# The last quarter of an MLP's down projection in seven products instead of eight, with two products kept in PSUM over all quarters

## The chip, the cores and the metric

The kernel runs on one core of a Trainium2 chip. The metric is the device time of one execution in microseconds; lower is better. The kernel before takes 1614.15 us (median of 3 runs, 1614.03 to 1615.59).

## The reference

Two layers of a decoder trunk, 512 tokens, model width 1024. Each layer mixes three branches (a short convolution, gated linear attention, sliding-window attention), and ends with an MLP of hidden width 4096, where the change acts:

```python
u = rms_norm(x, norm1_w[l])
proj = u @ w_in[l]
...
x = x + mixed @ w_o[l]
h = rms_norm(x, norm2_w[l])
x = x + jnp.square(jax.nn.relu(h @ w_up[l])) @ w_down[l]
```

## The kernel before

All large products are made in a split form: each float32 operand is divided into a high and a low part, and a product is three matmuls (high-high, low-high, high-low). A "unit" is a piece of weights that ScalarE (high part) and VectorE (low part) split ahead of TensorE, at most four units deep: a word such as `+dn51` in a list of an engine's work is the split of unit dn51. The hidden width is taken in four quarters of 1024: eight units of `w_up` (24 matmuls each), then the down projection of that quarter. In quarters 0 to 2 the 512 x 1024 by 1024 x 1024 product is cut 2 x 2 and made by Strassen's scheme (the variant with seven products; two units of 12 matmuls per product). For it VectorE forms sums of hidden blocks (`su`, `df`) and of weight blocks (`ta` to `td`), and takes each result tile out of PSUM (`rs`), four of the seven products into running sums in SBUF and three scaled into x. Quarter 3 is a plain product (`db`, `da`: eight units of 24 matmuls), beside which the running sums are folded into x (`fo`). Each engine works through its list in the written order.

Of the kernel before, what the change touches and what calls it, by code (L numbers as in the profile page):

```python
# [22 lines left out]
for _name, _n in SIZES.items():  # L23
# [6 lines left out]
SPLIT = 4  # L30
AHEAD = 3
TOKEN_KINDS = ("kva", "sq", "gv", "gr", "wa", "wb", "db", "da")
PRODUCTS = 7
PRODUCT = (0, 4, 5, 2, 3, 1, 6)
PLACE = [PRODUCT.index(i) for i in range(PRODUCTS)]
# [4 lines left out]
         for kind in ("gate", "br") for i in range(4)]  # L40
W_O = [f"{kind}{i}" for kind in ("wa", "wb") for i in range(4)]
MLP = [u for q in range(QUARTERS) for u in [f"up{8 * q + i}" for i in range(8)]
       + ([f"dn{14 * q + i}" for i in range(PRODUCTS * PAIRS)] if q < QUARTERS - 1 else
          [f"{half}{i}" for half in ("db", "da") for i in range(4)])]
# [40 lines left out]
dn30 dn31 dn32 dn33 dn34 dn35 dn36 dn37 dn38 dn39 dn40 dn41 up24 up25 up26 up27 up28 up29 up30 up31 db0 db1 db2 db3  # L85
da0.01 UT4 UT5 UT6 UT7 da0.23 da1 da2 da3""".split()
# [3 lines left out]
hh1 rl3 hh2 hh3 +up7 dh0 +dn0 rl4 hh4 sh0 rl5 +dn1 hh5 sh1 +dn2 rl6 hh6 rl7 +dn3 sh2 +dn4 sh3 +dn5 hh7 +dn6 +dn7 +dn8  # L90
+dn9 +dn10 +dn11 +dn12 +dn13 +up8 +up9 +up10 +up11 +up12 rl8 hh8 +up13 rl9 hh9 +up14 rl10 hh10 rl11 hh11 +up15 dh1
+dn14 rl12 hh12 +dn15 rl13 hh13 sh4 +dn16 rl14 sh5 hh14 sh6 rl15 +dn17 +dn18 sh7 hh15 +dn19 +dn20 +dn21 +dn22 +dn23
+dn24 +dn25 +dn26 +dn27 +up16 +up17 +up18 +up19 +up20 rl16 hh16 +up21 rl17 hh17 +up22 rl18 hh18 rl19 +up23 hh19 dh2
rl20 +dn28 hh20 sh8 rl21 +dn29 hh21 sh9 rl22 +dn30 hh22 sh10 rl23 +dn31 hh23 +dn32 sh11 +dn33 +dn34 +dn35 +dn36 +dn37
+dn38 +dn39 +dn40 +dn41 +up24 +up25 +up26 +up27 +up28 rl24 hh24 +up29 rl25 hh25 +up30 rl26 hh26 rl27 +up31 hh27 rl28
+db0 hh28 rl29 +db1 hh29 rl30 +db2 hh30 rl31 +db3 hh31 +da0 +da1 +da2 +da3 UT4 UT5 UT6 UT7 +gq0 +gq1 +gk0""".split()
# [6 lines left out]
su5 sl4 hl13 +dn16 su6 sl5 hl14 sl6 su7 +dn17 +dn18 rs14 rs15 +dn19 sl7 +dn20 rs16 rs17 td2 +dn21 td3 +dn22 rs18 rs19
+dn23 +dn24 rs20 rs21 tc2 +dn25 hl15 tc3 +dn26 rs22 rs23 +dn27 +up16 rs24 +up17 rs25 +up18 rs26 rs27 +up19 ta4 +up20
hl16 ta5 +up21 hl17 +up22 hl18 df2 +up23 hl19 dl2 su8 +dn28 tb4 sl8 hl20 su9 +dn29 tb5 sl9 su10 +dn30 hl21 hl22 sl10
su11 +dn31 +dn32 rs28 rs29 +dn33 sl11 +dn34 rs30 rs31 td4 +dn35 td5 +dn36 rs32 rs33 +dn37 +dn38 rs34 rs35 +dn39 hl23
# [54 lines left out]
for _l in range(DEPTH):  # L161
# [11 lines left out]
    add_fills(_l, [f"V{k}" for k in range(KT)])  # L173
# [4 lines left out]
X_TILES = [(_t, _half) for _half in (1, 0) for _t in range(TT)]  # L178
X_RIGHT = TT
# [21 lines left out]
def hybrid_trunk(nc, x, positions, params, w_in, gla_wa2, w_branch, w_o, w_up, w_down, norms, consts, gmask, out):  # L201
# [3 lines left out]
    with ctx:  # L205
# [59 lines left out]
        hq = [at("hidden_last_hi", 56, [KT, SEQ], f32r), at("hidden_last_lo", 48, [KT, SEQ], f32r)]  # L265
# [5 lines left out]
        gsum = [at(f"product_sums{i}", (80, 82, 92, 94)[i], [2, SEQ]) for i in range(4)]  # L271
# [47 lines left out]
        def sem(name):  # L319
# [17 lines left out]
         diff_ready, b12_summed, b11_summed, b21_summed, b22_summed, angle_ready, sines_ready) = map(sem, """  # L337
# [6 lines left out]
         diff_ready b12_summed b11_summed b21_summed b22_summed angle_ready sines_ready""".split())  # L344
# [32 lines left out]
        def raw_view(u):  # L377
# [3 lines left out]
            if kind in ("da", "db"):  # L381
                return down[i % 2][:, :, i // 2, SEQ * (kind == "db"):SEQ * (kind == "db") + SEQ]
# [107 lines left out]
        def _(pe):  # L490
# [34 lines left out]
            def token_unit(l, u, left_h, left_l, tiles=range(TT), ready=None, ready_at=None):  # L525
# [3 lines left out]
                h, lo = wh_rows[unit_at(l, u) % SPLIT], wl_rows[unit_at(l, u) % SPLIT]  # L529
# [74 lines left out]
            for l in range(DEPTH):  # L604
# [151 lines left out]
                for step in PE_LATE:  # L756
# [10 lines left out]
                    elif kind in ("db", "da"):  # L767
                        token_unit(l, word, hq[0], hq[1], pieces, hid_ready, lambda k: 8 * ((l + 1) * QUARTERS - 1) + k + 1)
# [5 lines left out]
        def _(act):  # L774
# [10 lines left out]
            def split_high(l, u):  # L785

                if u.startswith("dn"):
                    number = step_of(u)[1]
                    q, i, pair = number // 14, PRODUCT[number % 14 // 2], number % 2
                    if i in (0, 1, 5):  # L790
                        act.wait_ge(down_full[pair], (l * QUARTERS + q + 1) * 32)
                    else:
                        act.wait_ge({2: b11_summed, 3: b22_summed, 4: b12_summed, 6: b21_summed}[i],
                                    2 * (l * (QUARTERS - 1) + q) + pair + 1)
                elif u[0] == "d":
                    act.wait_ge(down_full[step_of(u)[1] % 2], (l + 1) * QUARTERS * 32)
# [36 lines left out]
            for l in range(DEPTH):  # L833
# [124 lines left out]
                for word in ACT_LATE:  # L958
# [37 lines left out]
        def _(dve):  # L996
# [104 lines left out]
            for l in range(DEPTH):  # L1101
# [410 lines left out]
```

## Time and profile before

| what | value |
|---|---|
| median of 3 runs | 1614.15 us |
| the profiled execution: its own time | 1614.83 us |
| its span | 1613.0 us |
| TensorE matmul, busy | 1586.1 us (98%) |
| VectorE, busy | 1011.3 us (63%) |
| ScalarE, busy | 723.2 us (45%) |
| mean granted TensorE clock | 0.996 |
| share of TensorE in the chain that ended last | 97% |

The span is the time between the first and the last event of the profiled execution. Busy time is the sum of the instructions of an engine; of a pipelined matmul it says less than the distance between the starts of two of them. The chain is followed back from the last instruction, at each step to what released it.

### The profile page before, as it was taken

How to read it: one execution, taken by the hardware profiler on the slowest of the kernel's cores; microseconds unless marked ns; L12 is line 12 of the kernel's file. 1: busy time of each engine (PE TensorE's matmuls, PEld its weight loads, DVE VectorE, ACT ScalarE, POOL GpSimd, SP SyncE). 2: the span in 40 equal slices, each digit the busy share in tenths (PEclk: the TensorE clock that was granted, in tenths of full speed). 3: DMA queues.
4: the chain of work that ended last, by engine and by line, in shares of the span. 5: the costliest groups of instructions: out<-in, count | busy, mean ns of one | idle time of the engine just before them, and what ended most of it. 6: DMA issues, size and time to landing. Idle time of an engine off the chain costs nothing.

```text
span 1613.0 us, 21047 instructions
## 1 busy us (share of the span) xinstructions
PE 1586.1 (98%) x7536; PEld 1302.6 (81%) x7536; DVE 1011.3 (63%) x1428; ACT 723.2 (45%) x1106; POOL 0.2 (0%) x4
## 2 busy tenths in 40 slices
PE   5999999999999999999999999999999999999999
PEld 4877778888888888888887877788888888888887
DVE  3576775445646969696346667745554578686952
ACT  4446563222336455544335475523233373636350
POOL 0000000000000000000000000000000000000000
PEclk9999999999999999999999999999999999999999
DMA  4331123223352141415022212223333514141301
GB/s 148 105 105 53 57 75 105 79 78 105 105 209 79 52 157 52 157 40 174 1 73 85 79 53 79 79 79 103 106 104 105 183 53 153 57 150 60 139 18 52
DMA packets 107574, 151.11 MB, mean 94 GB/s; under 512 B 4912, under 2 KB 81232, under 8 KB 107472
## 3 DMA queue, kind: packets, MB, share of 16 engines
q1 hardware_dynamic: 107040, 149.69, 27.9%
q8 instruction: 60, 0.98, 0.3%
q14 instruction: 42, 0.34, 0.1%
q10 hardware_dynamic: 432, 0.08, 0.0%
HBM read 147.67 MB, written 2.10 MB: 93 GB/s over the span
## 4 chain that ended last, share of the span: by engine, by line
PE 97%; ACT 1%; SPq 1%; DVE 1%; DMA 0%; DVEq 0%; ACTq 0%; issue 0%
PE acc L519 19%; PE acc L520 19%; PE acc L521 19%; PE acc L541 7%; PE acc L543 7%; PE acc L542 7%; PE acc L572 5%; PE acc L571 5%; PE acc L570 5%; PE bank L708 1%; PE bank L727 1%; PE bank L587 1%; PE bank L719 1%; PE bank L666 1%; PE bank L680 0%; DMA raw<-in_w_in_dram 0%
## 5 line engine op out<-in xcount | busy, mean ns | idle before, releaser
L519 PE MATMUL acc<-uh,wh 128*128 128x512 f32 x1152 | 453.3, 393 | 7.1 <-DVEq L1032 7.0
L521 PE MATMUL acc<-uh,wl 128*128 128x512 f32 x1152 | 449.1, 390 | 0.0
L520 PE MATMUL acc<-ul,wh 128*128 128x512 f32 x1152 | 449.0, 390 | 0.0
L519 PEld LDWEIGHTS acc<-uh,wh 128*128 128x128 f32 x1152 | 216.6, 188 | 58.0 <-DVE wl L1015 7.4
L804 ACT ACTIVATE wh<-raw 128x1024 fp32r<-128x1024 f32 x144 | 152.5, 1060 | 238.9 <-PE acc L521 147.3
L521 PEld LDWEIGHTS acc<-uh,wl 128*128 128x128 f32 x1152 | 216.5, 188 | 45.6
L520 PEld LDWEIGHTS acc<-ul,wh 128*128 128x128 f32 x1152 | 216.8, 188 | 43.8
L1015 DVE TENSOR_TENSOR wl<-raw,wh 128x1024 fp32r<-128x1024 f32 x144 | 176.4, 1225 | 89.3 <-ACT wh L804 77.9
L804 ACT ACTIVATE wh_rows<-raw_down 128x1024 fp32r<-128x1024 f32 x100 | 106.2, 1062 | 133.9 <-PE acc L572 35.5
L1015 DVE TENSOR_TENSOR wl_rows<-raw_down,wh_rows 128x1024 fp32r<-128x1024 f32 x100 | 122.5, 1225 | 58.6 <-ACT wh_rows L804 51.3
L1041 DVE TENSOR_TENSOR gate_tanh<-acc,rsqrt_rows 128x512 f32<-128x512 f32 x48 | 33.2, 691 | 116.2 <-PE acc L521 116.0
L541 PE MATMUL acc<-wh_rows,uh 128*128 128x512 f32 (+1 forms) x256 | 97.5, 381 | 6.8 <-DVE swa_qk_tokens L1129 6.4
L952 ACT ACTIVATE gate_tanh<-gate_tanh 128x512 f32<-128x512 f32 x40 | 25.3, 633 | 171.7 <-DVEq L1042 171.7
L543 PE MATMUL acc<-wl_rows,uh 128*128 128x512 f32 (+1 forms) x256 | 94.3, 368 | 0.0
L542 PE MATMUL acc<-wh_rows,ul 128*128 128x512 f32 (+1 forms) x256 | 94.3, 368 | 0.0
L804 ACT ACTIVATE wh_rows<-raw_branch 128x1024 fp32r<-128x1024 f32 x40 | 42.3, 1059 | 76.0 <-PE acc L543 65.7
L519 PE MATMUL acc<-yh,wh 128*128 128x512 f32 x192 | 74.7, 389 | 0.0
L520 PE MATMUL acc<-yl,wh 128*128 128x512 f32 x192 | 74.7, 389 | 0.0
L521 PE MATMUL acc<-yh,wl 128*128 128x512 f32 x192 | 74.7, 389 | 0.0
L1015 DVE TENSOR_TENSOR wl_rows<-raw_branch,wh_rows 128x1024 fp32r<-128x1024 f32 x40 | 49.0, 1224 | 31.2 <-ACT wh_rows L804 29.2
L1015 DVE TENSOR_TENSOR wl<-raw_branch,wh 128x512 fp32r<-128x512 f32 x48 | 33.3, 693 | 50.0 <-ACT wh L804 49.5
L541 PEld LDWEIGHTS acc<-wh_rows,uh 128*128 128x128 f32 x256 | 48.7, 190 | 18.7 <-DVE swa_qk_tokens L1129 7.3
(223 smaller groups left out, 2452.9 us busy)
## 6 DMA issues: line engine op xcount, KB each, us to landing
raw<-in_w_in_dram SPq DMA_DIRECT2D x40, 1024.0 KB, 5.2
raw<-in_w_up_dram SPq DMA_DIRECT2D x32, 1024.0 KB, 5.9
raw_down<-in_w_down_dram SPq DMA_DIRECT2D x32, 1024.0 KB, 8.2
raw_branch<-in_w_in_dram SPq DMA_DIRECT2D x12, 1024.0 KB, 5.0
raw_branch<-in_w_branch_dram SPq DMA_DIRECT2D x12, 1024.0 KB, 5.0
raw_branch<-in_w_o_dram SPq DMA_DIRECT2D x8, 1024.0 KB, 5.1
x_tokens<-in_x_dram SPq DMA_DIRECT2D x4, 512.0 KB, 5.6
raw_kv<-in_w_in_dram SPq DMA_DIRECT2D x4, 512.0 KB, 3.7
```

The lines of the kernel that those rows point to most:

```text
L519: nc.tensor.matmul(a[:], wh[slot][:, k, :], right_h, start=at_k == 0, stop=False)
L520: nc.tensor.matmul(a[:], wh[slot][:, k, :], right_l, start=False, stop=False)
L521: last = nc.tensor.matmul(a[:], wl[slot][:, k, :], right_h, start=False, stop=at_k == n - 1)
L541: nc.tensor.matmul(to, left_h[:, k, s], h[:, row, 0:cols], start=k == 0, stop=False)
L542: nc.tensor.matmul(to, left_l[:, k, s], h[:, row, 0:cols], start=False, stop=False)
L543: last = nc.tensor.matmul(to, left_h[:, k, s], lo[:, row, 0:cols], start=False, stop=k == KT - 1)
L570: nc.tensor.matmul(to[:], left[0], h[:, row, :], start=k == 0, stop=False)
L571: nc.tensor.matmul(to[:], left[1], h[:, row, :], start=False, stop=False)
L572: last = nc.tensor.matmul(to[:], left[0], lo[:, row, :], start=False, stop=k == BK - 1)
L804: nc.scalar.activation(split_view(True, u, l), raw_view(u), ACT.Copy).then_inc(hi_done, 1)
L1015: V.tensor_tensor(split_view(False, u, l), raw_view(u), split_view(True, u, l).bitcast(f32), ALU.subtract).then_inc(lo_done, 1)
L1041: V.tensor_tensor(gt[:, i % 4, :], a[:], rs[:], ALU.mult).then_inc(free, 1)
```

## The change

Quarter 3 is made by the seven products too, so the units `db` and `da` become `dn42` to `dn55`. Products 0 and 4 (the first two in order, "places" 0 and 1) are no longer taken out of PSUM in each quarter: they are accumulated over all four quarters in the four PSUM banks that the attention uses earlier, and read once, in quarter 3. Of the running sums in SBUF one is left (product 2, in quarter 3 also product 0); every other product is scaled straight into all the blocks of x that need it, each quarter. The seven products come in the order 0, 4, 5, 2, 3, 1, 6 as before. In quarter 3 VectorE's operations for a result tile are: place 0 one sum and one into x; place 1 two into x; place 2 one; place 3 one sum and three into x; place 4 two; places 5 and 6 one each. The diff, cut to its core (the counts of quarters in semaphore waits and the modulus of the weight slots follow from it):

```diff
-TOKEN_KINDS = ("kva", "sq", "gv", "gr", "wa", "wb", "db", "da")
+TOKEN_KINDS = ("kva", "sq", "gv", "gr", "wa", "wb")
 PRODUCTS = 7
 PRODUCT = (0, 4, 5, 2, 3, 1, 6)
+HELD = (0, 4)
 PLACE = [PRODUCT.index(i) for i in range(PRODUCTS)]
...
-       + ([f"dn{14 * q + i}" for i in range(PRODUCTS * PAIRS)] if q < QUARTERS - 1 else
-          [f"{half}{i}" for half in ("db", "da") for i in range(4)])]
+       + [f"dn{14 * q + i}" for i in range(PRODUCTS * PAIRS)]]
...
-tc4 tc5 rs36 +dn40 rs37 +dn41 +up24 rs38 +up25 rs39 fo0 +up26 rs40 +up27 rs41 fo1 fo2 fo3 +up28 hl24 fo4 fo5 +up29
-hl25 fo6 fo7 +up30 hl26 +up31 hl27 +db0 hl28 +db1 hl29 +db2 hl30 +db3 hl31 +da0 +da1 +da2 ry0 ry1 ry2 ry3 +da3 UT4 UT5
-UT6 UT7 +gq0 +gq1 +gk0 rz0 rz1 rz2 rz3""".split()
++up26 rs40 rs41 +up27 ta6 +up28 hl24 ta7 +up29 hl25 +up30 hl26 df3 +up31 hl27 dl3 +dn42 tb6 su12 hl28 +dn43 tb7 su13
+sl12 hl29 su14 +dn44 sl13 sl14 hl30 +dn45 su15 +dn46 td6 +dn47 sl15 +dn48 rs42 rs43 +dn49 rs44 rs45 td7 +dn50 rs46
+rs47 hl31 rs48 +dn51 rs49 +dn52 tc6 +dn53 rs50 rs51 tc7 +dn54 UT4 +dn55 UT5 UT6 +gq0 UT7 +gq1 +gk0 rs52 rs53 rs54 rs55""".split()
...
-        if _i % 2 == 0:
-            _even = (_i // 14 + (0, 1, 0, 1, 0, 1, 0)[_i % 14 // 2]) % 2 == 0
-            ACC_BANKS[f"p{_i // 2}"] = [0, 1] if _even else [2, 3]
+        if _i % 2 == 0 and PRODUCT[_i % 14 // 2] not in HELD:
+            _odd = sum(key[0] == "p" for key in ACC_BANKS) % 2
+            ACC_BANKS[f"p{_i // 2}"] = [2 * _odd, 2 * _odd + 1]
...
-    add_fills(_l, [f"V{k}" for k in range(KT)])
+    add_fills(_l, [f"V{k}" for k in range(KT)] + [f"held{i}{t}" for i in HELD for t in range(2)])
...
+X_DONE = sorted((max(PLACE[i] for i in products), row, half) for row, half, products in
+                ((0, 0, (0, 1)), (0, 1, (0, 2, 3, 5)), (1, 1, (0, 2, 4, 3)), (1, 0, (0, 2, 4, 6))))
+X_TILES = [(2 * _row + _t, _half) for _place in range(PRODUCTS) for _t in range(2)
+           for _p, _row, _half in X_DONE if _p == _place]
+X_RIGHT = max(n for n, (_, _half) in enumerate(X_TILES) if _half) + 1
...
-        hq = [at("hidden_last_hi", 56, [KT, SEQ], f32r), at("hidden_last_lo", 48, [KT, SEQ], f32r)]
...
-        gsum = [at(f"product_sums{i}", (80, 82, 92, 94)[i], [2, SEQ]) for i in range(4)]
+        gsum = at("product_sums", 80, [2, SEQ])
...
-                    if pair == 0:
-                        open_acc(l, key, t)
-                    to = acc[ACC_BANKS[key][t]]
+                    if i in HELD:
+                        held = f"held{i}{t}"
+                        to = open_bank(l, held) if q == 0 and pair == 0 else bank[FILL[l, held] % 4]
+                        first, end = q == 0, q == QUARTERS - 1
+                    else:
+                        if pair == 0:
+                            open_acc(l, key, t)
+                        to = acc[ACC_BANKS[key][t]]
+                        first = end = True
                     for row in range(2):
                         k = 2 * pair + row
                         s = slice(t * P, (t + 1) * P)
                         s22 = slice(2 * P + t * P, 2 * P + (t + 1) * P)
                         left = [(h11[z][:, k, s], h2[z][:, k, s], hs[z][:, k, 1, s], hs[z][:, k, 0, s], hd[z][:, k, s],
                                  hs[z][:, k, 2, s], h2[z][:, k, s22])[i] for z in range(2)]
-                        nc.tensor.matmul(to[:], left[0], h[:, row, :], start=k == 0, stop=False)
+                        nc.tensor.matmul(to[:], left[0], h[:, row, :], start=first and k == 0, stop=False)
                         nc.tensor.matmul(to[:], left[1], h[:, row, :], start=False, stop=False)
-                        last = nc.tensor.matmul(to[:], left[0], lo[:, row, :], start=False, stop=k == BK - 1)
+                        last = nc.tensor.matmul(to[:], left[0], lo[:, row, :], start=False, stop=end and k == BK - 1)
                     if t == 1:
                         last.then_inc(unit_done, 1)
-                    elif pair == 1:
+                    elif pair == 1 and i not in HELD:
                         last.then_inc(tile_done, 1)
+                    elif pair == 1 and end:
+                        last.then_inc(held_done, 1)
+                if i == HELD[-1] and pair == 1 and end and tiles[-1] == 1:
+                    pe.sem_inc(bank_full, 2 * len(HELD))
 
...
-                def down_sums(q, place, t):
-
-                    i = PRODUCT[place]
-                    a, free = tile_ready(dve, l, f"p{PRODUCTS * q + place}", t)
-                    if i in (1, 5, 6):
-                        row, half = {1: (0, 0), 5: (0, 1), 6: (1, 0)}[i]
-                        scaled_into_x(row, t, half, a[:]).then_inc(free, 1)
-                        return
-                    g = gsum[{0: 0, 2: 1, 3: 2, 4: 3}[i]][:, t, :]
-                    if q == 0:
-                        V.tensor_copy(g, a[:]).then_inc(free, 1)
+                def down_result(q, place, t):
+
+                    i, final = PRODUCT[place], q == QUARTERS - 1
+                    if i in HELD:
+                        b = FILL[l, f"held{i}{t}"] % 4
+                        a, free = bank[b], bank_free[b]
+                        if t == 0:
+                            dve.wait_ge(held_done, len(HELD) * l + HELD.index(i) + 1)
+                        else:
+                            dve.wait_ge(unit_done, unit_at(l, f"dn{14 * q + 2 * place + 1}") + 1 + UNIT_CREDIT)
                     else:
-                        V.tensor_tensor(g, g, a[:], ALU.add).then_inc(free, 1)
-
-                def fold(i):
-
-                    g1, g6, g5, g7 = (g[:] for g in gsum)
-                    if i == 1:
-                        V.tensor_tensor(g6, g6, g1, ALU.add)
-                    elif i == 3:
-                        V.tensor_tensor(g7, g7, g6, ALU.add)
-                    else:
-                        row, half, part = {0: (0, 0, g1), 2: (0, 1, g6), 4: (1, 1, g7), 5: (1, 0, g7),
-                                           6: (0, 1, g5), 7: (1, 1, g5)}[i]
-                        for t in range(2):
-                            scaled_into_x(row, t, half, part[:, t, :])
+                        a, free = tile_ready(dve, l, f"p{PRODUCTS * q + place}", t)
+                    p16 = gsum[:, t, :]
+                    if i == 2 and q == 0:
+                        last = V.tensor_copy(p16, a[:])
+                    elif i in (0, 2):
+                        last = V.tensor_tensor(p16, p16, a[:], ALU.add)
+                    tiles = {0: ((0, 0),), 1: ((0, 0),), 3: ((0, 1), (1, 1)), 4: ((1, 1), (1, 0)), 5: ((0, 1),), 6: ((1, 0),)}
+                    for row, half in tiles.get(i, ()):
+                        last = scaled_into_x(row, t, half, a[:])
+                    last.then_inc(free, 1)
+                    if i == 2 and final:
+                        V.drain()
+                        for row, half in ((0, 1), (1, 1), (1, 0)):
+                            scaled_into_x(row, t, half, p16)
+                    for at_place, _, _ in X_DONE if final else ():
+                        if at_place == place:
+                            V.drain().then_inc(x_upd, 1)
 
```

## Rows read from the trace of the kernel before

**Rows 1.** The page's busy times, instructions and shares of the span.

```profile
PE 1586.1 (98%) x7536; PEld 1302.6 (81%) x7536; DVE 1011.3 (63%) x1428; ACT 723.2 (45%) x1106; POOL 0.2 (0%) x4
```

**Rows 2.** Timeline of TensorE, third quarter, layer 0: start, duration (us), engine, line.

```profile
689.79 0.39 PE L570 MATMUL acc<-wh_rows,hidden_hi 128*128 128x512 f32 x1
690.02 0.39 PE L571 MATMUL acc<-wh_rows,hidden_lo 128*128 128x512 f32 x1
690.25 0.39 PE L572 MATMUL acc<-wl_rows,hidden_hi 128*128 128x512 f32 x1
```

**Rows 3.** Timeline of VectorE, same quarter.

```profile
699.73 1.23 DVE L1015 TENSOR_TENSOR wl_rows<-raw_down,wh_rows 128x1024 fp32r<-128x1024 f32 x1
701.05 1.47 DVE L1364 TENSOR_TENSOR product_sums<-product_sums,acc 128x512 f32<-128x512 f32 x2
702.61 1.22 DVE L1449 TENSOR_TENSOR raw_down<-raw_down 128x1024 f32<-128x1024 f32 x1
...
707.88 1.59 DVE L1349 SCALAR_TENSOR_TENSOR x_tokens<-acc,rsqrt_tokens_mlp_sq,x_tokens 128x512 f32<-128x512 f32 x2
```

More of the change, by code:

```diff
@@ L84 @@
 dn15 dn16 dn17 dn18 dn19 dn20 dn21 dn22 dn23 dn24 dn25 dn26 dn27 up16 up17 up18 up19 up20 up21 up22 up23 dn28 dn29
-dn30 dn31 dn32 dn33 dn34 dn35 dn36 dn37 dn38 dn39 dn40 dn41 up24 up25 up26 up27 up28 up29 up30 up31 db0 db1 db2 db3
-da0.01 UT4 UT5 UT6 UT7 da0.23 da1 da2 da3""".split()
+dn30 dn31 dn32 dn33 dn34 dn35 dn36 dn37 dn38 dn39 dn40 dn41 up24 up25 up26 up27 up28 up29 up30 up31 dn42 dn43 dn44
+dn45 dn46 dn47 dn48 dn49 dn50 dn51 dn52 dn53 UT4 UT5 UT6 UT7 dn54 dn55""".split()
 ACT_LATE = """+wa3 +wb0 +wb1 +wb2 +wb3 V0 V1 V2 V3 +up0 +up1 +up2 sq0 sq1 +up3 sq2 V4 V5 V6 V7 sq3 +up4 rl0 hh0 +up5 rl1 +up6 rl2
-hh1 rl3 hh2 hh3 +up7 dh0 +dn0 rl4 hh4 sh0 rl5 +dn1 hh5 sh1 +dn2 rl6 hh6 rl7 +dn3 sh2 +dn4 sh3 +dn5 hh7 +dn6 +dn7 +dn8
@@ L91 @@
[L91 to L95, printed above, removed]
@@ L96 @@
-+db0 hh28 rl29 +db1 hh29 rl30 +db2 hh30 rl31 +db3 hh31 +da0 +da1 +da2 +da3 UT4 UT5 UT6 UT7 +gq0 +gq1 +gk0""".split()
-DVE_LATE = """+wa3 +wb0 +wb1 ra0 +wb2 ra1 ra2 ra3 +wb3 V0 V1 V2 V3 +up0 +up1 ta0 +up2 rb0 rb1 rb2 rb3 +up3 ta1 V4 V5 V6 V7 RM +up4
-hl0 +up5 +up6 hl1 df0 hl2 hl3 +up7 dl0 +dn0 su0 tb0 hl4 sl0 su1 +dn1 hl5 sl1 tb1 +dn2 su2 hl6 su3 +dn3 rs0 +dn4 rs1
-sl2 +dn5 sl3 +dn6 rs2 rs3 td0 +dn7 td1 +dn8 rs4 rs5 +dn9 +dn10 rs6 rs7 tc0 +dn11 hl7 tc1 +dn12 rs8 rs9 +dn13 +up8 rs10
-+up9 rs11 +up10 rs12 rs13 +up11 ta2 +up12 hl8 ta3 +up13 hl9 +up14 hl10 df1 hl11 +up15 dl1 +dn14 tb2 su4 hl12 +dn15 tb3
@@ L103 @@
[L103 to L106, printed above, removed]
-tc4 tc5 rs36 +dn40 rs37 +dn41 +up24 rs38 +up25 rs39 fo0 +up26 rs40 +up27 rs41 fo1 fo2 fo3 +up28 hl24 fo4 fo5 +up29
@@ L108 @@
-hl25 fo6 fo7 +up30 hl26 +up31 hl27 +db0 hl28 +db1 hl29 +db2 hl30 +db3 hl31 +da0 +da1 +da2 ry0 ry1 ry2 ry3 +da3 UT4 UT5
-UT6 UT7 +gq0 +gq1 +gk0 rz0 rz1 rz2 rz3""".split()
+hh1 hh2 rl3 +up7 hh3 dh0 +dn0 rl4 hh4 sh0 +dn1 rl5 hh5 sh1 +dn2 rl6 hh6 +dn3 rl7 sh2 +dn4 hh7 sh3 +dn5 +dn6 +dn7 +dn8
++dn9 +dn10 +dn11 +dn12 +dn13 +up8 +up9 +up10 +up11 +up12 rl8 hh8 +up13 rl9 hh9 +up14 rl10 hh10 rl11 +up15 hh11 dh1
++dn14 rl12 hh12 +dn15 rl13 sh4 hh13 +dn16 rl14 sh5 hh14 sh6 +dn17 rl15 +dn18 hh15 sh7 +dn19 +dn20 +dn21 +dn22 +dn23
@@ new lines @@
++dn24 +dn25 +dn26 +dn27 +up16 +up17 +up18 +up19 +up20 rl16 hh16 +up21 rl17 hh17 rl18 +up22 hh18 rl19 +up23 hh19 dh2
++dn28 rl20 hh20 +dn29 rl21 sh8 hh21 +dn30 sh9 rl22 hh22 rl23 sh10 +dn31 +dn32 sh11 hh23 +dn33 +dn34 +dn35 +dn36 +dn37
++dn38 +dn39 +dn40 +dn41 +up24 +up25 +up26 +up27 +up28 rl24 hh24 +up29 rl25 hh25 +up30 rl26 hh26 rl27 +up31 hh27 dh3
++dn42 rl28 hh28 +dn43 rl29 sh12 hh29 rl30 +dn44 sh13 hh30 sh14 +dn45 rl31 hh31 +dn46 sh15 +dn47 +dn48 +dn49 +dn50
++dn51 +dn52 +dn53 +dn54 UT4 +dn55 UT5 UT6 +gq0 UT7 +gq1 +gk0""".split()
@@ new lines @@
+DVE_LATE = """+wa3 +wb0 +wb1 ra0 +wb2 ra1 ra2 ra3 +wb3 V0 V1 V2 V3 +up0 +up1 ta0 +up2 rb0 rb1 rb2 rb3 +up3 ta1 V4 V5 V6 V7 RM +up4
+hl0 +up5 +up6 hl1 hl2 df0 +up7 hl3 dl0 +dn0 su0 tb0 hl4 sl0 +dn1 su1 tb1 hl5 sl1 +dn2 su2 hl6 +dn3 su3 sl2 +dn4 sl3
++dn5 td0 +dn6 td1 +dn7 hl7 +dn8 rs4 rs5 +dn9 +dn10 rs6 rs7 tc0 +dn11 tc1 rs8 +dn12 rs9 +dn13 +up8 rs10 +up9 rs11 +up10
+rs12 rs13 +up11 ta2 +up12 hl8 ta3 +up13 hl9 +up14 hl10 df1 +up15 hl11 dl1 +dn14 tb2 su4 hl12 +dn15 tb3 su5 sl4 hl13
++dn16 su6 sl5 hl14 sl6 +dn17 su7 +dn18 td2 +dn19 sl7 +dn20 td3 +dn21 hl15 +dn22 rs18 rs19 +dn23 +dn24 rs20 rs21 tc2
@@ new lines @@
++dn25 tc3 rs22 +dn26 rs23 +dn27 +up16 rs24 +up17 rs25 +up18 rs26 rs27 +up19 ta4 +up20 hl16 ta5 +up21 hl17 +up22 hl18
+df2 +up23 hl19 dl2 +dn28 tb4 su8 hl20 +dn29 tb5 su9 sl8 hl21 +dn30 sl9 su10 hl22 su11 sl10 +dn31 +dn32 sl11 +dn33 td4
++dn34 td5 +dn35 hl23 +dn36 rs32 rs33 +dn37 +dn38 rs34 rs35 tc4 +dn39 tc5 rs36 +dn40 rs37 +dn41 +up24 rs38 +up25 rs39
++up26 rs40 rs41 +up27 ta6 +up28 hl24 ta7 +up29 hl25 +up30 hl26 df3 +up31 hl27 dl3 +dn42 tb6 su12 hl28 +dn43 tb7 su13
+sl12 hl29 su14 +dn44 sl13 sl14 hl30 +dn45 su15 +dn46 td6 +dn47 sl15 +dn48 rs42 rs43 +dn49 rs44 rs45 td7 +dn50 rs46
@@ L172 @@
             add_fills(_l, [_word])
-    add_fills(_l, [f"V{k}" for k in range(KT)])
+    add_fills(_l, [f"V{k}" for k in range(KT)] + [f"held{i}{t}" for i in HELD for t in range(2)])
     if _l < DEPTH - 1:
         add_fills(_l + 1, [f"UT{k}" for k in range(KT // 2, KT)])
-X_TILES = [(_t, _half) for _half in (1, 0) for _t in range(TT)]
-X_RIGHT = TT
+X_DONE = sorted((max(PLACE[i] for i in products), row, half) for row, half, products in
[3 more added lines that the diff above has]
+X_RIGHT = max(n for n, (_, _half) in enumerate(X_TILES) if _half) + 1
 PC = dict(cw=0, cb=12, ba=16, on=18, qn=19, kn=19 + SWA_DIM, sink=19 + 2 * SWA_DIM)
@@ L336, in hybrid_trunk @@
          x_summed, u_hi, u_ready, hid_val, hid_hi, hid_ready, sums_val, sums_hi, sums_ready, diff_val, diff_hi,
-         diff_ready, b12_summed, b11_summed, b21_summed, b22_summed, angle_ready, sines_ready) = map(sem, """
+         diff_ready, b12_summed, b11_summed, b21_summed, b22_summed, held_done, angle_ready, sines_ready) = map(sem, """
          par_free hi_done lo_done unit_done tile_done bank_full ready0 rs_ready a_ready ga_ready
@@ L343, in hybrid_trunk @@
          x_summed u_hi u_ready hid_val hid_hi hid_ready sums_val sums_hi sums_ready diff_val diff_hi
-         diff_ready b12_summed b11_summed b21_summed b22_summed angle_ready sines_ready""".split())
+         diff_ready b12_summed b11_summed b21_summed b22_summed held_done angle_ready sines_ready""".split())
         UNIT_CREDIT = SPLIT
@@ L380, in raw_view @@
                 return down_block(i // 2, i % 2)
-            if kind in ("da", "db"):
-                return down[i % 2][:, :, i // 2, SEQ * (kind == "db"):SEQ * (kind == "db") + SEQ]
             slot = SLAB[u] % 2
@@ L388, in raw_view, with split_view, split_ga @@
             return raw[slot][:, :, UNIT[u] % 2 * P:UNIT[u] % 2 * P + P]
-        def split_view(high, u, l=0):
+        def split_view(high, u):
             if by_rows(u):
-                w = (wh_rows if high else wl_rows)[unit_at(l, u) % SPLIT]
+                w = (wh_rows if high else wl_rows)[UNIT[u] % SPLIT]
                 return w[:, :, 0:KVA_COLS] if u.startswith("kva") else w[:]
-            return (wh if high else wl)[unit_at(l, u) % SPLIT][:, 0:k_tiles(u), :]
-        def split_ga(high, u, l=0):
-            return (wh_rows if high else wl_rows)[unit_at(l, u) % SPLIT][:, :, KVA_COLS:KVA_COLS + GLA_RANK]
+            return (wh if high else wl)[UNIT[u] % SPLIT][:, 0:k_tiles(u), :]
+        def split_ga(high, u):
+            return (wh_rows if high else wl_rows)[UNIT[u] % SPLIT][:, :, KVA_COLS:KVA_COLS + GLA_RANK]
         def raw_ga_view(u):
@@ L505, in unit @@
             def unit(l, u, right, pieces=(0, 1), ready=None, ready_at=None, gate=None, back=False):
-                n, slot, a = k_tiles(u), unit_at(l, u) % SPLIT, acc[ACC_BANKS[u][0]]
+                n, slot, a = k_tiles(u), UNIT[u] % SPLIT, acc[ACC_BANKS[u][0]]
                 order = [(k + n // 2) % n if back else k for k in range(n)]
@@ L528, in token_unit @@
                 cols = KVA_COLS + GLA_RANK if kind == "kva" else 2 * SLAB_COLS
-                h, lo = wh_rows[unit_at(l, u) % SPLIT], wl_rows[unit_at(l, u) % SPLIT]
+                h, lo = wh_rows[UNIT[u] % SPLIT], wl_rows[UNIT[u] % SPLIT]
                 if tiles[0] == 0:
@@ L551, in product @@
                 q, place, pair = step_of(u)[1] // 14, step_of(u)[1] % 14 // 2, step_of(u)[1] % 2
-                i, key = PRODUCT[place], f"p{PRODUCTS * q + place}"
-                n, m = l * QUARTERS + q, l * (QUARTERS - 1) + q
-                h, lo = wh_rows[unit_at(l, u) % SPLIT], wl_rows[unit_at(l, u) % SPLIT]
+                i, key, n = PRODUCT[place], f"p{PRODUCTS * q + place}", l * QUARTERS + q
+                h, lo = wh_rows[UNIT[u] % SPLIT], wl_rows[UNIT[u] % SPLIT]
                 if tiles[0] == 0:
                     pe.wait_ge(lo_done, unit_at(l, u) + 1)
-                    ready, first = ((hid_ready, 8 * n), (hid_ready, 8 * n + 4), (sums_ready, 4 * m), (sums_ready, 4 * m),
-                                    (diff_ready, 4 * m), (sums_ready, 4 * m), (hid_ready, 8 * n + 4))[i]
-                    pe.wait_ge(ready, first + 2 * pair + 2)
+                    ready, before = ((hid_ready, 8 * n), (hid_ready, 8 * n + 4), (sums_ready, 4 * n), (sums_ready, 4 * n),
+                                    (diff_ready, 4 * n), (sums_ready, 4 * n), (hid_ready, 8 * n + 4))[i]
+                    pe.wait_ge(ready, before + 2 * pair + 2)
                 for t in tiles:
-                    if pair == 0:
-                        open_acc(l, key, t)
-                    to = acc[ACC_BANKS[key][t]]
+                    if i in HELD:
[7 more added lines that the diff above has]
+                        first = end = True
                     for row in range(2):
@@ L766, in _ @@
                         product(l, word, pieces)
-                    elif kind in ("db", "da"):
-                        token_unit(l, word, hq[0], hq[1], pieces, hid_ready, lambda k: 8 * ((l + 1) * QUARTERS - 1) + k + 1)
                     elif l < DEPTH - 1:
@@ L788, in split_high @@
                     number = step_of(u)[1]
-                    q, i, pair = number // 14, PRODUCT[number % 14 // 2], number % 2
+                    n, i, pair = number // 14 + l * QUARTERS, PRODUCT[number % 14 // 2], number % 2
                     if i in (0, 1, 5):
-                        act.wait_ge(down_full[pair], (l * QUARTERS + q + 1) * 32)
+                        act.wait_ge(down_full[pair], (n + 1) * 32)
                     else:
[L793 to L796, printed above, removed]
+                        act.wait_ge({2: b11_summed, 3: b22_summed, 4: b12_summed, 6: b21_summed}[i], 2 * n + pair + 1)
                 else:
@@ L802, in split_high @@
                     act.wait_ge(par_full, (l + 1) * 16 * PARAM_DMAS)
-                    nc.scalar.activation(split_ga(True, u, l), raw_ga_view(u), ACT.Copy)
-                nc.scalar.activation(split_view(True, u, l), raw_view(u), ACT.Copy).then_inc(hi_done, 1)
+                    nc.scalar.activation(split_ga(True, u), raw_ga_view(u), ACT.Copy)
+                nc.scalar.activation(split_view(True, u), raw_view(u), ACT.Copy).then_inc(hi_done, 1)
             def split_ahead(l, u):
@@ L980, in _ @@
                     elif kind == "hh":
-                        if q == QUARTERS - 1:
-                            nc.scalar.activation(hq[0][:, k, :], hid[:, k, :], ACT.Copy).then_inc(hid_hi, 1)
-                        elif k < BK:
+                        if k < BK:
                             nc.scalar.activation(h11[0][:, k, :], hid[:, k, 0:2 * P], ACT.Copy).then_inc(hid_hi, 1)
@@ L987, in _ @@
                     elif kind == "dh":
-                        act.wait_ge(diff_val, l * (QUARTERS - 1) + i + 1)
+                        act.wait_ge(diff_val, l * QUARTERS + i + 1)
                         nc.scalar.activation(hd[0][:], hd_sum[:], ACT.Copy).then_inc(diff_hi, 1)
                     elif kind == "sh":
-                        act.wait_ge(sums_val, l * (QUARTERS - 1) * BK + i + 1)
+                        act.wait_ge(sums_val, l * QUARTERS * BK + i + 1)
                         nc.scalar.activation(hs[0][:, i % BK], hs_sum[:, i % BK], ACT.Copy).then_inc(sums_hi, 1)
@@ L1013, in split_low @@
                 if u.startswith("kva"):
-                    V.tensor_tensor(split_ga(False, u, l), raw_ga_view(u), split_ga(True, u, l).bitcast(f32), ALU.subtract)
-                V.tensor_tensor(split_view(False, u, l), raw_view(u), split_view(True, u, l).bitcast(f32),
+                    V.tensor_tensor(split_ga(False, u), raw_ga_view(u), split_ga(True, u).bitcast(f32), ALU.subtract)
+                V.tensor_tensor(split_view(False, u), raw_view(u), split_view(True, u).bitcast(f32),
                                 ALU.subtract).then_inc(lo_done, 1)
-                if not u.startswith("d") and slab_ends(u):
+                if not u.startswith("dn") and slab_ends(u):
                     V.drain().then_inc(raw_free[SLAB[u] % 2], 1)
@@ L1406, in _ @@
                         dve.wait_ge(hid_hi, l * QUARTERS * 8 + i + 1)
-                        if i // 8 == QUARTERS - 1:
-                            V.tensor_tensor(hq[1][:, k, :], hid[:, k, :], hq[0][:, k, :].bitcast(f32),
-                                            ALU.subtract).then_inc(hid_ready, 1)
-                        elif k < BK:
+                        if k < BK:
                             V.tensor_tensor(h11[1][:, k, :], hid[:, k, 0:2 * P], h11[0][:, k, :].bitcast(f32),
@@ L1420, in _ @@
                     elif kind == "dl":
-                        dve.wait_ge(diff_hi, l * (QUARTERS - 1) + i + 1)
+                        dve.wait_ge(diff_hi, l * QUARTERS + i + 1)
                         V.tensor_tensor(hd[1][:], hd_sum[:], hd[0][:].bitcast(f32), ALU.subtract).then_inc(diff_ready, 4)
@@ L1433, in _ @@
                         k = i % BK
-                        dve.wait_ge(sums_hi, l * (QUARTERS - 1) * BK + i + 1)
+                        dve.wait_ge(sums_hi, l * QUARTERS * BK + i + 1)
                         V.tensor_tensor(hs[1][:, k], hs_sum[:, k], hs[0][:, k].bitcast(f32),
@@ L1449, in _ @@
                             V.tensor_tensor(b22, b22, b11, ALU.subtract).then_inc(b22_summed, 1)
-                    elif kind == "fo":
-                        fold(i)
                     elif kind == "rs":
-                        down_sums(i // 14, i % 14 // 2, i % 2)
-                    elif kind in ("ry", "rz"):
-                        half = int(kind == "ry")
-                        a, free = tile_ready(dve, l, ("da", "db")[half], i)
-                        scaled_into_x(i // 2, i % 2, half, a[:]).then_inc(free, 1)
-                        V.drain().then_inc(x_upd, 1)
+                        down_result(i // 14, i % 14 // 2, i % 2)
 def constants():
```

## The prediction

> TensorE bounds the kernel: it is busy for 1586.1 of 1613.0 us [rows 1], and one matmul starts every 0.2267 us (689.79, 690.02, 690.25) [rows 2]. It hardly waits for anything, so fewer matmuls shorten the kernel, unless VectorE then falls behind.
>
> What is removed: in the last quarter the eight units of 24 matmuls become fourteen of 12, 168 instead of 192. Over two layers that is 48 x 0.2267 = 10.9 us, all on TensorE's path.
>
> What is added lies on VectorE, in these same fourteen units, 38.1 us of TensorE. In the third quarter of the kernel before, VectorE works there almost without a gap: fourteen splits (1.32 us each with the gap, 699.73 to 701.05), sums of weights (1.31), and one operation for each result tile (0.78 for a sum, 0.84 into x) [rows 3]. The split at 699.73 ends 11.2 us after the quarter's first product starts at 689.79 [rows 2, 3]. In the new last quarter the same split stands after the same work, but then come two operations per tile for places 0, 1 and 4 and four for place 3. Followed in the written order: both tiles of places 0 and 1 take 6.6 us, so the split for dn50 ends at 21.8, just in time; the first tile of place 3 costs 3.3, so that for dn51 ends at 28.8 where TensorE would start at 24.5; dn52 waits 2.0 more, and dn54 2 to 3. That is 7.8 us of waiting in layer 0, where transposes fill a part, and 9.4 in layer 1: 17.2, and about 1 more where layer 1 wants the left half of x. In quarters 0 to 2 VectorE has less to do, but nothing waits there.
>
> Sum: 1614.2 - 10.9 + 17.2 + 1 = 1621.5; I take 1621.
>
> The strongest way to the other side: VectorE runs ahead of my count by the 4 us that the first late split misses, because held tiles and earlier splits leave room, and most of the waiting vanishes; then the removed matmuls win and it takes 1606 us.
>
> Predicted 1621 us, range 1611 to 1626; faster by over 0.2% 0.14, within 0.2% 0.1, slower by over 0.2% 0.76.

## The result, and the profile after

The changed kernel takes 1628.40 us (median of 4 runs, 1627.67 to 1628.73) against 1614.34 us before: ratio 1.0084, 95% interval 1.0069 to 1.0099. It is 14.1 us slower, where 7 were forecast, and lies 2.4 us above the stated range. The profiled execution took 1627.67 us, 12.8 more than the profiled one before.

The page of the changed kernel, parts 1 and 4, and the VectorE group of part 5 for the splits of the down weights:

```profile
span 1625.9 us, 21123 instructions
...
PE 1582.5 (97%) x7488; PEld 1296.6 (80%) x7488; DVE 1060.9 (65%) x1488; ACT 743.0 (46%) x1128; POOL 0.2 (0%) x4
...
PE 90%; DVE 6%; DVEq 1%; ACT 1%; issue 1%; SPq 1%; DMA 0%; ACTq 0%
...
L1018 DVE TENSOR_TENSOR wl_rows<-raw_down,wh_rows 128x1024 fp32r<-128x1024 f32 x112 | 137.2, 1225 | 24.0 <-ACT wh_rows L809 14.9
```

Against [rows 1] TensorE has its 48 matmuls less, and VectorE 60 instructions more. In the chain TensorE has 90% where it had 97, and VectorE 6% where it had 1: in some stretches VectorE now sets the pace.

The stage can be laid out by the windows of the two traces: from 60 us to the start of quarter 3 in layer 0; quarter 3 in layer 0; from there to the first matmul of layer 1; on to quarter 3 in layer 1; that quarter. Columns: window, length, then busy time and instructions of each engine, granted TensorE clock, DMA share, GB/s. Before (the gap at the turn does not exist there):

```profile
60.00:771.40 711.40, 708.18 (x3346) 579.48 (x3345) 466.76 (x646) 329.51 (x497) 0.00 (x0) 1.00 0.29 97
771.40:816.70 45.30, 45.30 (x209) 37.73 (x208) 18.77 (x20) 13.10 (x15) 0.00 (x0) 1.00 0.04 12
816.70:1566.10 749.40, 745.98 (x3562) 612.33 (x3561) 485.97 (x687) 347.29 (x536) 0.00 (x0) 1.00 0.28 94
1566.10:1609.60 43.50, 43.50 (x193) 35.81 (x191) 12.08 (x13) 7.17 (x8) 0.00 (x0) 1.00 0.10 37
```

After:

```profile
60.00:771.90 711.90, 708.71 (x3347) 580.05 (x3346) 463.08 (x642) 332.43 (x502) 0.00 (x0) 1.00 0.29 97
771.90:818.60 46.70, 42.44 (x185) 33.80 (x183) 42.07 (x49) 20.20 (x23) 0.00 (x0) 0.96 0.00 1
818.60:823.30 4.70, 0.17 (x2) 0.06 (x1) 3.95 (x5) 3.28 (x4) 0.00 (x0) 0.99 0.24 67
823.30:1574.30 751.00, 747.59 (x3560) 613.53 (x3561) 483.45 (x685) 346.96 (x538) 0.00 (x0) 1.00 0.28 94
1574.30:1622.50 48.20, 40.77 (x169) 32.09 (x167) 40.85 (x48) 14.39 (x15) 0.00 (x0) 0.96 0.09 33
```

The 12.9 us between the spans are thus: 0.5 at the start of the program (it is there by 93 us, before anything that the change touches), 1.4 in quarter 3 of layer 0, 4.7 in a new gap at the turn of the layers, 1.6 behind it, and 4.7 in quarter 3 of layer 1. Quarters 0 to 2, with two products held in PSUM, are no slower: from the first matmul of quarter 0 of the down projection to the first of quarter 3 each layer takes 244.8 us in both kernels (526.59 to 771.39 and 1321.26 to 1566.06 before, 527.12 to 771.92 and 1329.54 to 1574.34 after). In quarter 3 VectorE is busy for 42.1 of 46.7 us, where it was for 18.8 of 45.3.

VectorE's timeline in quarter 3 of layer 0 of the changed kernel; it answers to [rows 3]. The two L1018 rows are the splits of dn51 and dn52:

```profile
795.55 0.69 DVE L1371 TENSOR_TENSOR product_sums<-product_sums,acc 128x512 f32<-128x512 f32 x1
796.33 2.08 DVE L1352 SCALAR_TENSOR_TENSOR x_tokens<-product_sums,rsqrt_tokens_mlp_sq,x_tokens 128x512 f32<-128x512 f32 x3
798.49 1.23 DVE L1018 TENSOR_TENSOR wl_rows<-raw_down,wh_rows 128x1024 fp32r<-128x1024 f32 x1
799.80 0.69 DVE L1371 TENSOR_TENSOR product_sums<-product_sums,acc 128x512 f32<-128x512 f32 x1
800.58 2.08 DVE L1352 SCALAR_TENSOR_TENSOR x_tokens<-product_sums,rsqrt_tokens_mlp_sq,x_tokens 128x512 f32<-128x512 f32 x3
802.73 1.23 DVE L1018 TENSOR_TENSOR wl_rows<-raw_down,wh_rows 128x1024 fp32r<-128x1024 f32 x1
```

and TensorE's timeline at the turn of the layers; it answers to [rows 2]:

```profile
818.36 0.39 PE L578 MATMUL acc<-wl_rows,hidden_hi 128*128 128x512 f32 x1
823.28 0.77 PE L520 MATMUL acc<-uh,wh 128*128 128x512 f32 x1 [4.53 <-DVE wl L1018]
823.84 0.63 PE L521 MATMUL acc<-ul,wh 128*128 128x512 f32 x1
824.27 0.63 PE L522 MATMUL acc<-uh,wl 128*128 128x512 f32 x1
```

The split of dn51 ends at 799.72, and TensorE, idle since dn50, starts dn51 at 799.77. At the turn it stands still for 4.7 us, and starts a matmul every 0.43 us behind that.

The list of waits of the changed kernel (engine, line, releaser: total us, times, longest). Here the rows that the kernel before has too, at the start and in the attention, are left out:

```profile
PE acc L576 <- DVE wl_rows L1018: 10.4, 5, 2.9
...
PE acc L520 <- DVE wl L1018: 4.5, 1, 4.5
PE bank L597 <- DVEq L1382: 0.6, 1, 0.6
PE acc L576 <- DVE x_tokens L1352: 0.5, 1, 0.5
```

Two things are open after this. Is VectorE's lateness the whole cause, or do seven products and held banks cost something themselves? And what ends the wait of 4.5 us: the list names the split of weights (L1018), but the split of gq0 had ended at 818.61. VectorE's rows there:

```profile
817.38 1.23 DVE L1018 TENSOR_TENSOR wl<-raw,wh 128x1024 fp32r<-128x1024 f32 x1 [0.18 <-issue]
818.77 0.75 DVE L1033 SCALAR_TENSOR_TENSOR ul<-bank,norm_weights,uh 128x512 fp32r<-128x512 f32 x1 [0.16 <-issue]
819.70 1.23 DVE L1018 TENSOR_TENSOR wl<-raw,wh 128x1024 fp32r<-128x1024 f32 x1 [0.18 <-issue]
821.11 1.22 DVE L1018 TENSOR_TENSOR wl<-raw,wh 128x1024 fp32r<-128x1024 f32 x1 [0.18 <-issue]
822.42 0.75 DVE L1352 SCALAR_TENSOR_TENSOR x_tokens<-acc,rsqrt_tokens_mlp_sq,x_tokens 128x512 f32<-128x512 f32 x1
```

The last is `rs52`, which takes the first tile of place 5 out of accumulator 0, the one that gq0 writes. It ends at 823.17, and TensorE starts at 823.28.

### The profile page after: what moved, and what is told of

Same layout as the page of the kernel before. It is cut to its first block, busy times and chain, and to the rows that moved or that the text cites. A ratio compares the mean times of both kernels' runs of the same rounds, so it can differ in the third digit from the quotient of the medians.

```text
span 1625.9 us, 21123 instructions
## 1 busy us (share of the span) xinstructions
PE 1582.5 (97%) x7488; PEld 1296.6 (80%) x7488; DVE 1060.9 (65%) x1488; ACT 743.0 (46%) x1128; POOL 0.2 (0%) x4
## 4 chain that ended last, share of the span: by engine, by line
PE 90%; DVE 6%; DVEq 1%; ACT 1%; issue 1%; SPq 1%; DMA 0%; ACTq 0%
PE acc L520 19%; PE acc L522 18%; PE acc L521 18%; PE acc L542 5%; PE acc L544 5%; PE acc L543 5%; PE acc L576 4%; PE acc L578 3%; PE acc L577 3%; DVE wl_rows L1018 2%; PE bank L578 1%; PE bank L576 1%; PE bank L577 1%; DVE x_tokens L1352 1%; PE bank L718 1%; PE bank L737 1%
## 5 line engine op out<-in xcount | busy, mean ns | idle before, releaser
L1018 DVE TENSOR_TENSOR wl<-raw,wh 128x1024 fp32r<-128x1024 f32 x144 | 176.3, 1225 | 90.0 <-ACT wh L809 79.0
L809 ACT ACTIVATE wh_rows<-raw_down 128x1024 fp32r<-128x1024 f32 x112 | 118.9, 1062 | 155.3 <-PE acc L578 61.4
L1018 DVE TENSOR_TENSOR wl_rows<-raw_down,wh_rows 128x1024 fp32r<-128x1024 f32 x112 | 137.2, 1225 | 24.0 <-ACT wh_rows L809 14.9
L576 PE MATMUL acc<-wh_rows,hidden_sums_hi 128*128 128x512 f32 x192 | 75.7, 394 | 6.2 <-DVE wl_rows L1018 5.6
L578 PE MATMUL acc<-wl_rows,hidden_sums_hi 128*128 128x512 f32 x192 | 75.2, 392 | 0.0
L577 PE MATMUL acc<-wh_rows,hidden_sums_lo 128*128 128x512 f32 x192 | 75.2, 392 | 0.0
```

What stands on the lines that cost most here:

```text
L576: nc.tensor.matmul(to[:], left[0], h[:, row, :], start=first and k == 0, stop=False)
L809: nc.scalar.activation(split_view(True, u), raw_view(u), ACT.Copy).then_inc(hi_done, 1)
L1018: V.tensor_tensor(split_view(False, u), raw_view(u), split_view(True, u).bitcast(f32), ALU.subtract).then_inc(lo_done, 1)
```

## Experiments

All start from the changed kernel; its time is 1628.4 us. Each was timed beside the kernel before, which took 1614.48 us (1614.49 in the last one).

### Accumulator 0 freed earlier

```diff
-tc7 +dn54 UT4 +dn55 UT5 UT6 +gq0 UT7 +gq1 +gk0 rs52 rs53 rs54 rs55
+tc7 +dn54 UT4 +dn55 UT5 UT6 rs52 +gq0 UT7 rs53 +gq1 +gk0 rs54 rs55
```

> The changed kernel with one thing moved: VectorE takes the two tiles of product 1 (place 5, accumulators 0 and 1) out before its splits of gq0 and gq1, instead of after the split of gk0. Same instructions, same counts. Theory: at the turn from layer 0 to 1 TensorE's 4.9 us gap (818.36 to 823.28) is a wait for accumulator 0, which is free only at 823.2; then the gap shrinks to about 1 us, the half-rate stretch behind it (8 starts in 3.45 us) goes too, and the kernel takes 1624 us (1623 to 1625.5). Rival, as the list of waits names it: TensorE waits there for the split weights of gq0; these now come 0.9 us later, so the kernel stays at 1628.4 or takes up to 1 us more.

Measured: 1622.37 us (1621.37 to 1623.76), ratio to before 1.0049 (1.0034 to 1.0064). The turn of the layers in its trace:

```profile
817.77 0.39 PE L578 MATMUL acc<-wl_rows,hidden_hi 128*128 128x512 f32 x1
819.01 0.50 PE L520 MATMUL acc<-uh,wh 128*128 128x512 f32 x1 [0.85 <-DVE wl L1018]
819.35 0.39 PE L521 MATMUL acc<-ul,wh 128*128 128x512 f32 x1
```

The gap is 1.2 us instead of 4.9 and no slow starts follow. With the split of gq0 made later by the move, the time fell by 6.0 us: the wait was for the accumulator, and the rival is out. The median is 0.6 us below the range expected. The two profiled executions differ by 4.8 us (1627.67 and 1622.85), which lies inside the 2.9 to 5.4 us that the range stands for.

This trace shows one thing more. Behind the wait for dn51 in layer 0 the granted clock was 1.00 (799.1 to 801.9), where the changed kernel had 0.50 (799.7 to 802.5), and still quarter 3 took the same 46.7 us (771.3 to 818.0). There VectorE's list sets the pace, and the slow starts are hidden in it.

### Without the running sum's way into x

```diff
                     if i == 2 and final:
                         V.drain()
-                        for row, half in ((0, 1), (1, 1), (1, 0)):
-                            scaled_into_x(row, t, half, p16)
```

> The changed kernel without the six operations of quarter 3 per layer that scale the running sum into x (place 3: three for each of two tiles); this part of the result is left out. It takes 4.3 us of VectorE's work per layer away (2.16 per tile with the gaps) and no matmul. Theory: from dn50 on VectorE's list sets TensorE's pace in quarter 3, so the time falls by VectorE's work one for one, 4.3 us in each layer and 1.5 us of half-rate matmuls: 1619 us (1617.5 to 1620.5). Rival (the seven products or the held banks cost TensorE's time themselves, VectorE's lateness is hidden elsewhere): 1626 us or more.

Measured: 1618.17 us (1617.94 to 1619.26), ratio 1.0022 (1.0013 to 1.0032). Its list of waits:

```profile
PE acc L520 <- DVE wl L1018: 4.5, 1, 4.5
PE acc L576 <- DVE wl_rows L1018: 4.3, 4, 2.3
```

Of the waits for split down weights 4.3 us are left of 10.4, while the wait at the turn is the same. Twelve VectorE operations less, and no matmul less, are worth 10.2 us in the medians and 9.7 between the profiled executions. Of these the two quarters gave 9.1: they took 42.2 and 43.6 us (771.18 to 813.35, 1569.04 to 1612.60) instead of 46.7 and 48.2, for 8.6 us of work taken from VectorE. The 1.5 us that I had expected from fewer slow starts did not come: behind the wait for dn54 in layer 1 (1606.64 to 1610.04) and at the turn (818.00 to 821.44) TensorE still starts a matmul every 0.43 us.

### One operation per tile

```diff
-                    for row, half in tiles.get(i, ()):
+                    for row, half in tiles.get(i, ())[:(0 if i == 0 else 1) if final else 2]:
```

beside the edit of the experiment before.

> The changed kernel with only one VectorE operation for each result tile in quarter 3, as in the quarters of the kernel before (12 operations per layer left out: the six of the running sum, the ones of product 0 into x, the second ones of products 4 and 3); all matmuls stay. Theory: no split is late any more, all of TensorE's waits in quarter 3 go, and what is left is the removed matmuls (10.9 us) less a small wait at the turn of the layers: 1605 us (1603.5 to 1608), faster than the kernel before. Rival (quarter 3 by seven products, or two products held in PSUM, costs by itself): over 1614 us.

Measured: 1611.49 us (1610.07 to 1612.26), ratio 0.998 (0.9971 to 0.999). The windows of quarter 3 of layer 0 and of the gap behind it:

```profile
771.30:811.20 39.90, 39.90 (x185) 33.05 (x183) 33.80 (x37) 19.40 (x22) 0.00 (x0) 1.00 0.00 1
811.20:816.00 4.80, 0.15 (x1) 0.01 (x1) 4.10 (x5) 4.02 (x3) 0.00 (x0) 0.90 0.23 62
```

The quarter now takes 39.9 us, with TensorE busy all through: 5.4 less than the 45.3 before, which is 24 matmuls at 0.2267 us. In layer 1 it takes 38.1 (1566.6 to 1604.7), again 5.4 less. But the time missed its expectation by 6.5 us. The turn, which I had thought would mend itself once VectorE was lighter, has the same 4.8 us gap, with thirteen intervals of 0.43 us between starts behind it: `rs52` stands behind three splits and four transposed tiles of layer 1 in VectorE's list, whatever came earlier.

### Kept busy in two waits

```diff
+            def keep_busy(l, name, more, n):
+                f = FILL[l, name]
+                pe.wait_ge(bank_free[f % 4], f // 4 + 1 + more)
+                for _ in range(n):
+                    nc.tensor.matmul(bank[f % 4][:], h2[0][:, 0, 0:P], h2[0][:, 0, :], start=True, stop=True)
...
+                        if step == "gq0.0" and l:
+                            keep_busy(l, "UT4", 1, 18)
                         unit(l, word, u_tile, pieces, u_ready, lambda k: u_count(l, 0, k), back=True)
...
+                        if word == "dn54" and l == DEPTH - 1:
+                            keep_busy(l, "held00", 1, 12)
                         product(l, word, pieces)
```

> The changed kernel with 30 matmuls more, of no use, in a free PSUM bank, where TensorE would wait: 18 (4.1 us) before gq0 of layer 1, where it waits 4.7 us, and 12 (2.7 us) before dn54 of layer 1, where it waits 3.1 us. Theory: behind these two waits TensorE starts a matmul only every 0.43 us instead of 0.227 for some 3 us because it stood idle; kept busy it goes on at the full rate and the kernel is 3.2 us faster although it does more: 1625.2 us (1624.5 to 1626.5). Rival (the slow starts come from late operands or from anything else but the idle time): 1628.4 us or up to 1 us more.

Measured: 1624.61 us, four times from 1622.55 to 1626.77, all below the lowest of the changed kernel (1627.67); ratio 1.0063 (1.0048 to 1.0078). TensorE at the turn, and windows behind it (first row) and around dn51 of layer 1, which had the same wait but was not filled (second and third):

```profile
819.11 4.24 PE L505 MATMUL bank<-hidden_hi 128*128 128x512 f32 x18
823.78 0.47 PE L526 MATMUL acc<-uh,wh 128*128 128x512 f32 x1 [0.43 <-issue]
```

```profile
823.70:827.50 3.80, 3.72 (x16) 3.11 (x17) 3.08 (x4) 2.30 (x4) 0.00 (x0) 1.00 0.17 60
...
1599.70:1602.70 3.00, 0.20 (x1) 0.00 (x0) 2.88 (x4) 0.00 (x0) 0.00 (x0) 1.00 0.00 0
1602.70:1606.00 3.30, 3.29 (x8) 2.62 (x9) 3.09 (x5) 0.00 (x0) 0.00 (x0) 0.50 0.00 0
```

The same windows of the changed kernel, before and behind the start of gq0:

```profile
818.60:823.20 4.60, 0.14 (x1) 0.00 (x0) 3.95 (x5) 3.23 (x3) 0.00 (x0) 1.00 0.22 59
823.20:827.00 3.80, 3.72 (x10) 2.99 (x11) 3.09 (x4) 2.30 (x4) 0.00 (x0) 0.55 0.19 66
```

With idle time filled the granted clock behind it is 1.00 where it was 0.55 (and 1.00 behind the filling before dn54 too, 1615.6 to 1619.4), and 30 useless matmuls more make the kernel 3.8 us faster by the medians. The price of the waits was partly the clock. Two of the four times are near 1622.7 us and two near 1626.6. The profiled execution is one of the slower two (1626.42). In it the half rate showed up behind another wait, unfilled, where dn52's late split hides most of it, and it lasted longer in the attention of layer 1, which the edit does not touch: there the clock was 0.58 (890.0 to 897.3), where the changed kernel had 0.77 (891.0 to 898.4). This may be why the times spread; the faster two have no trace.

### Both: one operation per tile, and accumulator 0 freed earlier

The edits of the first and the third experiment together.

> Both edits at once: one VectorE operation per result tile in quarter 3 (12 per layer left out, that part of the result with them), and the two tiles of place 5 taken out of accumulators 0 and 1 before the splits of gq0 and gq1. With the first edit alone 1611.5 us were measured; its trace has no wait in the fourteen units, but a gap of 5.1 us before gq0 of layer 1 (810.96 to 816.02) and then fourteen starts in 5.7 us instead of 3.0. Theory: VectorE's order around accumulator 0 is all that is left beside the 48 removed matmuls, so the gap and the slow starts go: 1604.5 us (1603.5 to 1606), 10 us under the kernel before. Rival (seven products and held banks cost 5 us or more by themselves): 1608 us or more.

Measured: 1606.50 us (1605.9 to 1606.84), ratio 0.9947 (0.993 to 0.9963): 8.0 us faster than before. Its trace still has 1.5 us of waits at the turn:

```profile
PE acc L520 <- DVE wl L1018: 1.2, 2, 1.0
...
PE bank L597 <- DVEq L1381: 0.3, 1, 0.3
```

It is 0.5 us above the range expected by the theory, and 1.5 below the rival's. The 48 matmuls are worth 10.9 us and these waits cost 1.5; 1.4 us of the difference are left. The trace does not put them on the products or the held banks: the quarters 3 take 39.9 and 38.1 us (772.6 to 812.5, 1562.6 to 1600.7), free of waits, and quarters 0 to 2 take 244.8 us in each layer, as in the kernel before. But quarter 0 of layer 0 starts at 527.88 us, where it started at 526.59 before. These 1.3 us arise before anything that the change touches, and there the profiled executions of the changed kernel and its variants spread from 526.4 to 527.9 us.

## Why the prediction was right in its direction and too small in its size

**The main cause.** Quarter 3 of the down projection now makes VectorE split fourteen units of weights, form the sums of Strassen's scheme, and carry 26 operations on result tiles, beside 38 us of TensorE's work (a unit, here dn42 to dn55, is a piece of weights that has to be split before TensorE can use it). It can't: TensorE waits for split weights, and at the turn from layer 0 to layer 1 for an accumulator that VectorE empties late. With one operation per result tile instead (12 left out in each layer, and a part of the result with them, all matmuls kept) and the two tiles of product 1 (place 5) taken out ahead of most of the next layer's splits, the kernel took 1606.5 us, against 1614.5 before and 1628.4 with the change. So 22 us of the changed kernel are VectorE's lateness and what follows from it, and the removed matmuls do bring a gain.

**The matmuls removed: right.** 48 matmuls at 0.2267 us, 10.9 us, were forecast. Where VectorE kept up, quarter 3 took 39.9 us in layer 0 against 45.3, and 38.1 in layer 1 against 43.5: 5.4 per layer, 10.9 in all within rounding. Nothing was forecast for quarters 0 to 2, and nothing came: they take 244.8 us in each layer of both kernels.

**VectorE's lateness in the fourteen units: right by place, and its sum partly by luck.** The forecast followed VectorE's list with durations from the third quarter of the kernel before. It had the split for unit dn50 just in time, that for dn51 4.3 us late, dn52 2.0 more and dn54 2 to 3: 7.8 us in layer 0 and 9.4 in layer 1, 17.2 in all. The quarters took 46.7 and 48.2 us, where 39.9 and 38.1 would have been free of waits: 6.8 and 10.1, 16.9 in sum. TensorE did start dn51 at 799.77, 0.05 us after its split ended. But two errors met in that sum. VectorE ran 0.7 us ahead of the count at dn50 and 1.0 at dn51, since the operations on one result tile follow each other closer than counted (two of them took 1.44 to 1.5 us, where 1.62 and 1.68 were put). And 1.5 us of layer 1's 10.1 are slow matmuls behind the wait for dn54, for which the forecast had no term. Without them VectorE's lateness is 15.4 us, where 17.2 were forecast. With the six operations left out that carry the running sum into x in each layer (2.16 us per tile with the gaps), and nothing else changed, the kernel took 1618.2 us, 10.2 less.

**The turn of the layers: the step that failed.** "About 1 more where layer 1 wants the left half of x" was the term; it measured 6.3 us, 4.7 as a gap before the first matmul of layer 1 and 1.6 as slow starts behind it (a matmul every 0.43 us instead of 0.227). The forecast looked at who needs x, and not at who needs the accumulator. Unit gq0, the first of layer 1, writes accumulator 0, which product 1 (place 5) still held. VectorE empties it only after the split of gk0, the third unit of layer 1, at 823.17, and TensorE starts at 823.28. In the kernel before the same order did no harm, because VectorE had little to do there: the first tile of the last product, in the same accumulator, was out at 814.7, two microseconds before gq0:

```profile
813.94 0.75 DVE L1349 SCALAR_TENSOR_TENSOR x_tokens<-acc,rsqrt_tokens_mlp_sq,x_tokens 128x512 f32<-128x512 f32 x1
816.71 0.39 PE L519 MATMUL acc<-uh,wh 128*128 128x512 f32 x1
```

With the tile of product 1 taken out before the split of gq0 in the changed kernel, and the second before that of gq1, the gap fell from 4.9 to 1.2 us and the kernel took 1622.4 us, 6.0 less. The Trainium skill (TensorE: Matmul & The Clock Gate, "Architectural detail") calls VectorE a strict first-in-first-out engine; the trace agrees, as a tile that TensorE had finished before 810 us was taken out only at 822.42, when its place in the list came.

**The clock: a term that was missing.** The kernel before has a granted clock of 1.00 at the turn and in both quarters 3, the level of 2.4 GHz. In the changed kernel TensorE stood idle for 4.7 us at the turn; for the next 3.8 us the granted clock was 0.55, nearly all at the level of 1.2 GHz, with a start every 0.43 us instead of 0.227. This cost 1.6 us there and 1.5 behind the wait for dn54 in layer 1. Behind the wait for dn51 in layer 0 the clock fell to 0.50 too and cost nothing: with the accumulator freed earlier it was 1.00 there, and quarter 3 took the same 46.7 us, as VectorE's next split sets the pace. Filling the waits at the turn and before dn54 with 30 matmuls of no use kept the clock at 1.00 behind both and made the kernel faster: 1624.6 us, with single times from 1622.6 to 1626.8. The Trainium skill (TensorE: Matmul & The Clock Gate, "Wait — 56ns, not 53.3ns?") gives 426.7 ns from start to start of a 512-column matmul at the lower level, and the trace agrees: 0.43. At the upper level the page has 215.7 ns and this kernel 226.7; the measurement decides.

**The sum.** Forecast: 10.9 less, 17.2 and 1 more, +7.3 us. Measured in the two traces: 10.9 less, 16.9 and 6.3 more, and 0.5 at the program's start, +12.8, which is the 12.9 between the spans within rounding. Of the 5.6 us between 12.9 and the forecast's 7.3, the turn of the layers is 5.3. The medians are 14.1 us apart, 1.2 more than the profiled spans: the profiled execution of the changed kernel (1627.67) is its fastest of four, and that of the kernel before (1614.83) lies 0.5 above its median. These 1.2 us lie in the scatter between executions.

**The strongest way to the other side** was that VectorE would run 4 us ahead of the count, from held tiles and earlier splits, and most waits vanish. The split for dn48 ended 11.2 us into quarter 3, exactly as counted, and that for dn51 was 1.0 us ahead; so the room from held tiles in quarters 0 to 2 was of no use in quarter 3.

## What to carry to other kernels

Before TensorE's work is traded for another engine's, lay that engine's list of the very stretch beside it, with durations from a neighbouring stretch that is already full: here it gave VectorE's lateness as 17.2 us, where some 15.4 were measured. Then ask at the end of the stretch for every resource, and not only for data: which accumulator does the next unit open, who empties it, and what stands before that in an in-order list. The wait that a profile names for a wait on several semaphores may be the wrong one; compare the end of the named instruction (818.61) with the start (823.28) before believing it.

## What the runs showed of the hardware

Equal waits of TensorE were not followed by an equal clock. In the changed kernel the idle time of about 3 us before dn51 brought half-rate starts in layer 0 and none in layer 1 (the next start 0.34 us later). With the waits before gq0 and dn54 filled with useless matmuls, dn51 of layer 1 had a granted clock of 0.50. Nor does it take a different program. Up to dn51 of layer 0 the changed kernel and the one with the accumulator freed earlier are the same instructions, with nearly the same wait, and only the first of these two executions falls to the half rate there (clock 0.50 and 1.00):

```profile
799.77 0.79 PE L576 MATMUL acc<-wh_rows,hidden_sums_hi 128*128 128x512 f32 x1 [2.82 <-DVE wl_rows L1018]
...
799.18 0.50 PE L576 MATMUL acc<-wh_rows,hidden_sums_hi 128*128 128x512 f32 x1 [2.80 <-DVE wl_rows L1018]
```

So whether a wait of about 3 us costs the clock as well can't be read from one trace, and it varies from one execution to the next.
